# One input group projected from unmodulated rows, with the scale folded into its weights, and the weight loads reordered

**Trace summary.** How to read it: one execution, slowest core, us unless ns; L and a number is a source line. 1 busy time by engine, 2 the same in 40 slices (tenths; PEclk the granted TensorE clock), 3 DMA queues, 4 the chain that set the end, 5 groups by cost and what they waited for, 6 DMA issues and landing times.

```text
span 462.1 us, 7133 instructions; the slowest of 8 cores (459.3 to 462.2 us)
## 1 busy us (share of the span) xinstructions
PE 402.8 (87%) x2391; PEld 219.2 (47%) x2402; DVE 238.2 (52%) x380; ACT 143.4 (31%) x270; POOL 122.0 (26%) x160
## 2 busy tenths in 40 slices
PE   0311937999999999999999999999999999999992
PEld 0211424555465556555555555555445555544441
DVE  0302054865558899798322332233335738357965
ACT  1401275653323433333322222222112222223421
POOL 5300033233240077600132212242112223121521
PEclk9999977999999999999999999999999999999997
DMA  7999899955379906060006000019910050297344
GB/s 169 192 163 165 173 304 242 197 71 76 58 110 154 133 2 92 0 92 3 0 12 93 1 0 1 1 23 142 221 74 0 0 184 1 46 284 313 143 173 193
DMA packets 27013, 49.68 MB, mean 107 GB/s; under 512 B 1512, under 2 KB 17376, under 8 KB 26961
## 3 DMA queue, kind: packets, MB, share of 16 engines
q0 software_dynamic: 17760, 19.92, 31.0%
q1 hardware_dynamic: 8929, 28.24, 19.6%
q10 hardware_dynamic: 288, 1.05, 0.8%
HBM read 60.32 MB, written 9.27 MB: 151 GB/s over the span
## 4 chain that ended last, share of the span: by engine, by line
PE 76%; DMA 11%; DVE 5%; issue 3%; POOL 3%; ACT 1%; DVEq 0%; POOLq 0%; ACTq 0%; SPq 0%
PE pbk L363 43%; PE pbk L511 12%; DMA w_v<-w_in 10%; PE pbk L475 6%; PE pbk L480 6%; PE pbk L414 4%; DVE st L713 1%; DMA xin<-xp 1%; DVE pt L621 1%; PE pbk L387 1%; DVE xn L663 1%; POOL rr L836 1%; PE pbk L450 1%; PE pbk L487 1%; PE pbk L502 1%
## 5 line engine op out<-in xcount | busy, mean ns | idle before, releaser
L882 POOL TENSOR_TENSOR mergedT<-sma,smb 128x412 bf16<-128x412 bf16 (+1 forms) x40 | 40.7, 1018 | 160.8 <-DVE smb L783 160.8
L780 DVE TENSOR_TENSOR sma<-pbk,sma 128x412 bf16<-128x412 f32 (+1 forms) x40 | 23.5, 588 | 99.7 <-PE pbk L475 99.7
L363 PE MATMUL pbk<-hT,w_ma 128*128 128x412 bf16 (+1 forms) x320 | 62.4, 338 | 0.0
L363 PE MATMUL pbk<-hT,w_mb 128*128 128x412 bf16 (+1 forms) x320 | 62.4, 337 | 0.0
L511 PE MATMUL pbk<-w_out,mergedT 128*128 128x512 bf16 x250 | 54.9, 379 | 0.3
L602 ACT ACTIVATE sma<-pbk 128x412 bf16<-128x412 f32 (+1 forms) x40 | 20.6, 514 | 100.1 <-PE pbk L363 100.1
L363 PEld LDWEIGHTS pbk<-hT,w_ma 128*128 128x128 bf16 x320 | 31.0, 98 | 25.8 <-issue 1.6
L363 PEld LDWEIGHTS pbk<-hT,w_mb 128*128 128x128 bf16 x320 | 31.2, 98 | 24.7
L511 PEld LDWEIGHTS pbk<-w_out,mergedT 128*128 128x128 bf16 x256 | 25.0, 98 | 30.1
L387 PE MATMUL pbk<-ident_b,xn 128*128 128x128 bf16 x128 | 12.1, 251 | 29.8 <-DVE xn L663 29.6
L475 PE MATMUL pbk<-sga,w_bab 128*128 128x412 bf16 (+1 forms) x160 | 34.4, 337 | 0.0
(11 more groups left out here) (128 smaller groups left out, 509.1 us busy)
## 6 DMA issues: line engine op xcount, KB each, us to landing
xhi<-xp SPq DMA_DIRECT2D x8, 512.0 KB, 15.6
w_f<-w_out SPq DMA_DIRECT2D x2, 2048.0 KB, 11.8
xlo<-xp SPq DMA_DIRECT2D x8, 512.0 KB, 12.7
yp<-xhi SPq DMA_DIRECT2D x8, 512.0 KB, 3.2
yp<-xlo SPq DMA_DIRECT2D x8, 512.0 KB, 2.6
xin<-xp SPq DMA_DIRECT2D x6, 512.0 KB, 10.3
w_scale<-w_ada POOLq DMA_DIRECT2D x2, 1024.0 KB, 22.2
w_shift<-w_ada POOLq DMA_DIRECT2D x2, 1024.0 KB, 34.1
```

The source lines that it names most:

```text
L363: ins = e.matmul(bk[:, 0:c1 - c0], w[:, k, j * 128:(j + 1) * 128], hT[:, k, c0:c1], start=k == 0, stop=k == 7)
L780: e.tensor_tensor(sma[n % 3][:, 0:w], bk[:, 0:w], sma[n % 3][:, 0:w], ALU.mult).then_inc(s("t1"), up("t1", (i, p)))
L882: e.tensor_tensor(mergedT[:, i, c0:c1], sma[n][:, 0:c1 - c0], smb[n][:, 0:c1 - c0], ALU.add).then_inc(s("merged"), up("merged", (i, p)))
```

**Timings so far.**

| | before |
|---|---|
| median of 3 runs | 463.05 us (462.94 to 463.43) |
| the profiled execution | 463.77 us |
| span of its cores | 459.3 to 462.2 us |
| TensorE (PE) busy | 402.8 us (87%) |
| VectorE (DVE) busy | 238.2 us (52%) |
| ScalarE (ACT) busy | 143.4 us (31%) |
| GpSimd (POOL) busy | 122.0 us (26%) |

**Computes.**

```python
mod = jax.nn.silu(c) @ w_ada + b_ada
shift, scale, gate = jnp.split(mod, 3, axis=-1)
h = rmsnorm(x, norm_gain) * (1.0 + scale[:, None]) + shift[:, None]
z = h @ w_in                       # D_MODEL 1024 -> 4608
a, ga, u, v, gb, ma, mb = split(z) # a, ga, u, v, gb: 512 each; ma, mb: 1024 each
# a feeds a causal pooling mixer, v (gelu, layernorm) a spatial gate; both branches
# are gated, projected, merged, projected by w_out, and added to x under gate
```

**Patch.** Stage E now only copies the transposed rows to hT, unmodulated. The weights of a come in f32 on SyncE's queue (`wa_f`); VectorE and ScalarE multiply them by the prompt's scale into bf16 (stage wa), and a of blocks 0 to 2 is computed from the copied rows. GpSimd makes a plain bf16 copy of the weights of a (`wa_s`) for the sample rows, and for the product with shift, a constant for each feature. It then issues the loads of shift and v. When shift is there, stage R modulates hT in place, and twelve v tiles follow; then the last block goes through T, E, a and R, and the last four v tiles follow. `w_ada` is cut by columns in place of rows, and all x loads are issued on SyncE.

```diff
-WEIGHTS = ("scale0", "scale1", "shift0", "shift1", "a", "v", "u", "gb", "ga",
+WEIGHTS = ("scale0", "scale1", "a", "shift0", "shift1", "v", "u", "gb", "ga",
...
-    w_from = {"scale0": w_ada_v[:, 0:4, D:2 * D], "scale1": w_ada_v[:, 4:8, D:2 * D],
+    w_from = {"scale0": w_ada_v[:, :, D:D + 512], "scale1": w_ada_v[:, :, D + 512:2 * D],
...
-    order += [("W", n) for n in ("scale0", "scale1", "shift0", "shift1", "a", "v")]
+    order = [("const", "first"), ("c",), ("W", "scale0"), ("W", "scale1"), ("const", "negh")]
     for t in (0, 1, 2, 3, SAMPLE):
         order += [("X", t), ("root", t, t + 1), ("xn", t)]
-    order += [("T", 0), ("T", "s"), ("mod", "scale"), ("mod", "shift"), ("E", 0), ("E", "s"), ("a", 0)]
...
+    order += [("T", 0), ("T", "s"), ("E", 0), ("E", "s"), ("mod", "scale", 0), ("wa", 0), ("mod", "scale", 1), ("wa", 1)]
+    for b in range(3):
+        if b < 2:
+            n = 4 * b + 4
+            order += [("X", n), ("X", n + 1), ("root", n, n + 2), ("xn", n), ("xn", n + 1), ("a", 0, b), ("X", n + 2), ("a", 1, b),
+                      ("X", n + 3), ("root", n + 2, n + 4), ("xn", n + 2), ("xn", n + 3), ("a", 2, b)]
             if b == 0:
+                order += [("a", 3, 0), ("T", 1), ("E", 1), ("wa", "s"), ("W", "shift0"), ("W", "shift1"), ("W", "v")]
+            else:
+                order += [("T", 2), ("E", 2), ("a", 3, 1)]
+        else:
+            order += [("a", g, b) for g in range(4)]
+    order += [("mod", "shift", 0), ("mod", "shift", 1), ("R", 0), ("R", "s"), ("R", 1), ("R", 2)]
+    for t in range(16):
+        if t == 12:
+            order += [("T", 3), ("E", 3)] + [("a", g, 3) for g in range(4)] + [("a", "s"), ("R", 3), ("W", "u"), ("const", "rest")]
+        order += [("v", t)] + ([("vn", t - 1)] if t > 0 else [])
+        if 4 <= t < 8:
+            order += [("X", t + 8)]
+        if t in (8, 9, 10):
+            order += {8: [("root", 12, 16), ("xn", 12)], 9: [("xn", 13), ("xn", 14)], 10: [("xn", 15)]}[t]
...
+                g, b = at_
+                bk = bank(("a", g, b), "a", (g, b))
+                for k in range(8):
+                    pe.wait_ge(s("xh"), at("xh", (b, k // 2)))
+                    pe.wait_ge(s("waD" if k % 2 == 0 else "waA"), at("waD" if k % 2 == 0 else "waA", k))
+                    ins = e.matmul(bk[:, :], slot_of["a"][:, k, g * 128:(g + 1) * 128], hT[:, k, NS + b * 512:NS + (b + 1) * 512],
+                                   start=k == 0, stop=k == 7)
...
+                for k in (4 * half, 4 * half + 2):
+                    e.tensor_scalar(slot_of["a"][:, k, :], wa_f[:, k, :], s1[:, k, 16:17], None, ALU.mult).then_inc(s("waD"), up("waD", k))
...
+                for q in range(4):
+                    view = bank_of["T", b, q][:, :].bitcast(BF16).rearrange("p (k c) -> p k c", c=512)
+                    e.tensor_copy(hT[:, 2 * q:2 * q + 2, NS + b * 512:NS + (b + 1) * 512], view).then_inc(s("xh"), up("xh", (b, q)))
...
+                dve.wait_ge(s("bank"), at("bank", ("a", 3, b)))
+                for k in (0, 1, 2, 4, 5):
+                    dve.wait_ge(s("shift"), at("shift", k // 4))
+                    e.tensor_scalar(hT[:, k, here], hT[:, k, here], s1[:, k, 16:17], shift[:, k, 16:17], ALU.mult, ALU.add).then_inc(
+                        s("rD"), up("rD", (b, k)))
...
+                if name == "v":
+                    pool.wait_ge(s("xT"), at("xT", SAMPLE))
+                elif name == "u":
+                    pool.wait_ge(s("bank"), at("bank", ("a", "s")))
...
+            elif stage == "wa" and at_[0] == "s":
+                for half in range(2):
+                    pool.wait_ge(s(f"d_wa{half}"), 16)
+                    ks = slice(4 * half, 4 * half + 4)
+                    e.tensor_copy(wa_s[:, ks, :], wa_f[:, ks, :]).then_inc(s("wa_s"), up("wa_s", half))
...
-                if t == 4:
+                if t == 12:
                     sp.wait_ge(s("d_v_low"), 16)
```

More of the change, by code:

```diff
@@ L153, in emit @@
             slot_of[name] = sb("w_" + name, [128, 2, 4, 512], BF16, at_)
-        elif name[:-1] in ("scale", "shift"):
-            slot_of[name] = sb("w_" + name, [128, 4, D], BF16, at_)
         else:
@@ L178, in emit @@
     pb2 = const("pb2", [128, 4], F32)
+    hs17 = const("hs17", [128, 8, NC_MOD], BF16)
     s1 = const("s1", [128, 8, NC_MOD], F32)
@@ L182, in emit @@
     aT = const("aT", [128, 4, 32], F32)
+    beta = const("beta", [128, 4], F32)
     psumT = const("psumT", [128, 4, NS], F32)
@@ L190, in emit @@
     xn = [sb(f"xn{i}", [128, D], BF16, (O_TEMP if i < 4 else O_UG) + i % 4 * 2048) for i in range(8)]
-    xn_s = sb("xns", [NS, D], BF16, O_C + 12288)
+    xn_s = sb("xns", [NS, D], BF16, O_RING + 5 * SLOT)
+    wa_f = sb("wa_f", [128, 8, 512], F32, O_C)
+    wa_s = sb("wa_s", [128, 8, 512], BF16, O_RING + 6 * SLOT)
     vg = [sb(f"vg{i}", [128, 512], F32, O_TEMP + 8192 + i * 2048) for i in range(3)]
-    cT_f = sb("cTf", [128, 8, NC_GATE], F32, O_TEMP + 8192)
-    h_mid = sb("hmid", [128, 8, NS], F32, O_TEMP + 8192 + 2048)
+    cT_f = sb("cTf", [128, 8, NC_GATE], F32, O_TEMP + 12288)
+    xsT = sb("xsT", [128, 8, NS], BF16, O_TEMP + 13856)
+    h_mid = sb("hmid", [128, 8, NS], F32, O_TEMP + 13344)
     stg_pw = sb("stg_pw", [128, 512], F32, O_UG + 8192)
@@ L242, in emit @@
         w_from[name] = w_in_v[:, :, col:col + 512]
-    w_last = {"scale0": ("mod", "scale"), "scale1": ("mod", "scale"), "shift0": ("mod", "shift"), "shift1": ("mod", "shift"),
-              "a": ("a", 3, 4), "v": ("v", SAMPLE), "u": ("u", 3, 4), "gb": ("gb", 3, 4), "ga": ("ga", 3, 4),
+    w_last = {"scale0": ("mod", "scale", 0), "scale1": ("mod", "scale", 1), "shift0": ("mod", "shift", 0),
+              "shift1": ("mod", "shift", 1), "a": ("a", 3, 3), "v": ("v", SAMPLE), "u": ("u", 3, 4), "gb": ("gb", 3, 4), "ga": ("ga", 3, 4),
               "ma0": ("ma", 3, 4), "mb0": ("mb", 3, 4), "bab0": ("bb", 3, 4), "ma1": ("ma", 7, 4), "mb1": ("mb", 7, 4)}
@@ L253, in emit @@
                (4, 4): [("gated w", 6)], (5, 4): [("gated w", 7)]}
-    order = [("const", "first"), ("c",)]
-    order += [("W", n) for n in ("scale0", "scale1", "shift0", "shift1", "a", "v")]
+    order = [("const", "first"), ("c",), ("W", "scale0"), ("W", "scale1"), ("const", "negh")]
     for t in (0, 1, 2, 3, SAMPLE):
         order += [("X", t), ("root", t, t + 1), ("xn", t)]
-    order += [("T", 0), ("T", "s"), ("mod", "scale"), ("mod", "shift"), ("E", 0), ("E", "s"), ("a", 0)]
[L259 to L263, removed]
-            if b == 0:
[L265 to L276, removed]
@@ L277, in emit @@
             order += [("const", "load")]
-        order += [("W", ("u", "gb", "ga", "ma0")[b])]
+    order += [("W", "gb"), ("W", "ga"), ("W", "ma0")]
     order += [("W", "mb0")]
@@ L354, in wait_h @@
             for q in range(b + 1):
-                pe.wait_ge(s("hD"), at("hD", (q, 5)))
-                pe.wait_ge(s("hA"), at("hA", (q, 7)))
+                pe.wait_ge(s("rD"), at("rD", (q, 5)))
+                pe.wait_ge(s("rA"), at("rA", (q, 7)))
         def feature_major(key, name, j, p, sem, by):
@@ L367, in pe_program @@
             if stage == "T" and at_[0] == "s":
-                bk = bank(("T", "s"), "hS", 0)
+                bk = bank(("T", "s"), "xsT", 0)
                 pe.wait_ge(s("ident_b"), at("ident_b", 0))
@@ L389, in pe_program @@
             elif stage == "mod":
-                which = at_[0]
-                bk = bank(("mod", which), "s1" if which == "scale" else "shift", 0)
+                which, half = at_
+                bk = bank(("mod", which, half), "s1" if which == "scale" else "shift", half)
                 pe.wait_ge(s("silu_c"), at("silu_c", 0))
-                wait_weights(which + "0")
-                wait_weights(which + "1")
-                for n in range(8):
+                wait_weights(f"{which}{half}")
@@ L396, in pe_program @@
+                for n in range(4):
                     for k in range(8):
-                        ins = e.matmul(bk[:, n * NC_MOD:(n + 1) * NC_MOD], slot_of[f"{which}{k // 4}"][:, k % 4, n * 128:(n + 1) * 128],
+                        ins = e.matmul(bk[:, n * NC_MOD:(n + 1) * NC_MOD], slot_of[f"{which}{half}"][:, k, n * 128:(n + 1) * 128],
                                        cT[:, k, 0:NC_MOD], start=k == 0, stop=k == 7)
-                ins.then_inc(s("bank"), up("bank", ("mod", which)))
-            elif stage == "a":
[L401 to L405, removed]
+                ins.then_inc(s("bank"), up("bank", ("mod", which, half)))
+            elif stage == "a" and at_[0] == "s":
+                bk = bank(("a", "s"), "aT", 0)
+                pe.wait_ge(s("wa_s"), at("wa_s", 1))
+                pe.wait_ge(s("hs17"), at("hs17", 1))
+                for g in range(4):
+                    for k in range(8):
+                        ins = e.matmul(bk[:, g * NC_MOD:(g + 1) * NC_MOD], wa_s[:, k, g * 128:(g + 1) * 128], hs17[:, k, :],
+                                       start=k == 0, stop=k == 7)
```

(119 more changed lines are left out.)

15 lines of the change are left out of this document (6 added, 9 removed).

**Estimate beforehand.** The prediction took loads, not TensorE, to bound the first 76 us. From 72 us, some 38 us of work plus 8 us of waits put u at 118 to 120 against 126, gaining about 6 us: 457.5 us, between 450 and 465.

**Effect.** The kernel now needs 2.2% more time.

| | before | changed |
|---|---|---|
| median | 463.24 us (462.94 to 464.06, 4 runs) | 473.87 us (472.09 to 475.17, 4 runs) |
| ratio, 95% interval | | 1.022 (1.0194 to 1.0246) |
| profiled execution | 463.77 us | 474.83 us |
| span of its cores | 459.3 to 462.2 us | 466.0 to 473.2 us |
| TensorE busy on the slowest core | 402.8 us | 414.6 us |

The change made the kernel 10.6 us slower.

The account below looks back on a forecast made before the run.

Parts of the forecast that it names:

- The earlier start of a: In the kernel's head, with fewer loads ahead of it, the first a starts near 36 us in place of 47.
- The sum's 7.2 us for the load of a weight of 1 MB: In the early loads, a bf16 weight of 1 MB costs all DMA engines 7.2 us.
- Three blocks of a and their transposes fill TensorE to about 65 us: After the first a near 36 us, three blocks of 7.1 us each plus transposes occupy TensorE to about 65 us.
- 38 us left until u, and 8 us of new waits: From 72 us TensorE has some 38 us of work until u, plus 8 us of new waits: u at 118 to 120.
- u the sum put near 126 us: Kernel before: fourth v tile done at 75.6 us, about 49 us left and 1 us idle, ending near 126 us.
- The way to the other side: Shift and v come 6 us later and VectorE holds TensorE 8 us longer in v: 468 us; slower has chance 0.23.
- nothing behind u takes a gain back: From u on, TensorE is full, so the gain of about 6 us is kept to the end.

**Why the prediction was wrong.**

The forecast was 457.5 us, 6 us faster, on the ground that the first a would start 11 us earlier. It came out at 473.9 us, 10.6 us slower.

**The main cause.** The last block of x stood behind twelve v tiles, so that its normalisation queued on GpSimd and VectorE between the statistics of v tiles. TensorE idled 5.7 us around its transposes and 2.9 us before the thirteenth v tile, and worked at a lower granted clock behind that. With the last block loaded, transposed and multiplied ahead of shift, and its modulation ahead of the ninth v tile, the kernel took 466.0 us: 7.4 us of the 10.6 came back. With only its loads, transposes and copy ahead it took 467.5 us, 5.8 us back. The second cost was GpSimd's cast of a's weights, which stretched two of VectorE's operations from 1.4 to 4.6 us: with nothing but the cast moved to ScalarE the kernel took 469.8 us, 3.6 us back. With the block ahead, u's weights loaded early and the cast moved, the kernel took 462.2 us against 464.5 us before on that chip, so the two costs, with what follows from them, hold all of the loss.

**The earlier start of a** was forecast at 36 us and measured at 37.9 on the slowest core: right. The loads were 3 us late, shift complete by 68.5 us and v by 74.8 us where 65 and 72 were forecast, and neither held TensorE up. The sum's 7.2 us for the load of a weight of 1 MB is 0.3 us short: 7.2 us is for 1.00 MB on the page, and such a weight is 1.05 MB.

**"Three blocks of a and their transposes fill TensorE to about 65 us"** failed: it was 74.9 us, and the first v tile started at 78.8 in place of 72 us, behind the product with shift (1.8 us) and a wait of 2.2 us for the first modulation. The term left out the cast's hold on VectorE (the second block's transposes lasted from 46.2 to 53.2 us, where 2.5 us is their length at full clock) and the low clock: 0.66 between 50 and 60 us, where 24 matmuls took 7.6 us.

**"38 us left until u, and 8 us of new waits"** is the other failed step: from the first v tile to the first u 59.6 us were measured in place of 46. The waits were sized well: around the last block they came to 8.6 us. What was missing is what comes behind a wait: the last block's a took 10.0 us and not 7.1, and the 40 matmuls of the last v tiles 11.8 and not 8.9, 5.9 us together on the slowest core and 2.4 to 3.5 us on the others; the first twelve v tiles took 22.3 us in place of 21.2. With matmuls of no use put into those waits the two took 7.1 and 8.9 us on an undisturbed core, which shows that the waits cost clock as well as time. The remaining gap is work that the sum forgot: the sample tile of v (1.8 us), the products ahead of u (3.1 us), and the new product for the sample rows (1.0 us). The first two are in the kernel before as well, whose u the sum put near 126 us and which started it at 129.2, so they explain the gap to the forecast and no part of the loss.

**The slowest core sets the time**, and the sum was made for one core. In the profiled executions the median core went from 461.3 to 468.5 us, 7.2 us, and the slowest from 462.2 to 473.2 us, 11.0. The slowest core was granted a mean clock of 0.961, the quickest (466.0 us) 0.977; before, seven of eight cores had 0.983 to 0.985. So near 4 us of the loss in that execution is spread between cores.

**The way to the other side** that the prediction named, 468 us by shift and v 6 us later and by VectorE holding the v stage up 8 us longer, had the right engine and too small a price; the late loads in it did no harm.

**The deeper bound.** The change takes work that is light for VectorE (a) forward and puts off all that is heavy for it (v, 1.65 us of VectorE per tile) until shift is there. Before, its first v statistic ran at 59.7 us, in time in which TensorE had nothing to do; after, at 84.8 us. With both faults mended VectorE was at work from 92.5 us to 132.1 us with a single wait of 1.2 us, and TensorE, 9.1 us early at u, waited 4.4 us for it there and lost 2.3 us more at the lower clock behind the wait. That left 2.4 us, which is what the kernel gained. So the prediction's step that nothing behind u takes a gain back, since TensorE is full from there on, fails as well: behind an early u TensorE was not full, and waited for VectorE. That is seen in the trace; no run made VectorE's line shorter to prove it.

**What to carry to other kernels.**

When a reorder fills an idle engine early, write down what the other engines will do in the stage that was emptied and in the one that is now dense; here VectorE's line per v tile (1.65 us) was nearly as long as TensorE's (1.77 us), and anything put between its entries came late. Put the transposes and copies of a block well ahead of the stage that paces the helper engine, not inside it. Count a wait in a matmul stream for itself and, as a possible second cost, for the slower clock behind it, and judge by the slowest of the cores.

**What the hardware showed that was not expected.**

A cast of 2048 elements a partition on GpSimd (1.9 and 2.4 us) held two tensor_scalar of VectorE on f32 for 2.3 us each, where they take 0.7 us. Behind four waits of 1.2 to 1.7 us, with bursts of 0.6 to 1.4 us between them, the slowest core was granted 0.71 in the next ten microseconds; on a core with those waits filled with matmuls it was 1.00. Not every wait cost clock: on one core of the changed kernel the 40 v matmuls behind the wait of 2.9 us took 8.9 us, their length at full clock, and on the slowest core 11.8. The cores of one execution differed as a whole: the same kernel had 0.961 on one core and 0.977 on another, and their spans differ by 7.2 us.
